# A hybrid encoder trunk step: attention steps in another order, and a second place for the output products

## The edit

`schedule()` makes another list, and three things around it follow.

- The exponential and the combination become steps of their own (`exp`, `comb`), and so does the division (`div`, right behind its `pv`).
- In the sample's units: where the next two units have one map each, the scores of the unit two ahead stand between the first and the second transpose group, and the value products of the unit before between the second and the third. The exponential for those scores stands behind the last group.
- The output transposes (`ytr`) stand ahead of that unit's own transposes, behind the next unit's scores, in place of at the unit's end.
- The output products have three places in place of one: banks 2 and 3 (as before), banks 4 and 5 for the second and fourth tile of the order, and banks 0 and 1 for the last but one, whose products stand behind all units. Narrow tiles' odd score slot moves from bank 4 to bank 1. `rows` comes one or two units after the last product of its tile, and the next tile's products are held back only where they share its place.

```diff
--- before.py
+++ after.py
@@ -89,6 +89,8 @@
 FIRST_PROJ = 3
 QUOTA = {0: 3, 1: 3, 2: 3, 3: 3, 4: 2, 5: 2, 6: 1}
 YTR = 2
+NARROW_MIX = (1, 3)
+NARROW_END = 7
 LAST_ROWS = [("tm", "cv", 3), ("tm", "cv", 4)]
@@ -118,6 +120,16 @@
 def proj_steps(t):
     return KT if t == SAMPLE else 2 * KT
+
+
+def mix_place(n):
+
+    return 1 if n in NARROW_MIX else 2 if n == NT - 2 else 0
+
+
+def same_place(n):
+
+    return [m for m in range(n) if mix_place(m) == mix_place(n)]
 def schedule():
@@ -127,49 +139,76 @@
     waiting = []
     finish = []
     hold = [FIRST[ORDER.index(SAMPLE) + 1] + FIRST_PROJ]
-
-    def qk(i):
-        return [("qk", i, m) for m in range(maps_of(i))]
+    begun = [0]
+
+    def scores(i):
+
+        new = []
+        if begun[0] <= i < len(units):
+            begun[0] = i + 1
+            if i:
+                new.append(("comb", i - 1))
+            for m in range(maps_of(i)):
+                new += [("qk", i, m), ("exp", i, m)]
+        return new
     def take(i, most):
         new = []
         while waiting and most and i >= hold[0]:
-            n, q = waiting.pop(0)
+            n, q = waiting[0]
+            if n >= NT - 2 and i < len(units):
+                break
+            waiting.pop(0)
             new.append(("proj", n, q))
             most -= 1
             if q == proj_steps(ORDER[n]) - 1:
                 new.append(("square", n))
-                finish.append(n)
-                hold[0] = i + 2
+                late = 1 if width(units[min(i, len(units) - 1)][0]) > BANK else 2
+                finish.append((i + late, n))
+                if mix_place(n + 1) == mix_place(n):
+                    hold[0] = i + late + 1
         return new
-    steps += qk(0) + LAST_ROWS
+    steps += scores(0) + LAST_ROWS
     for i, (t, kind, h) in enumerate(units):
         nk = -(-width(t) // P)
         groups = [("tr", i, g) for g in range(-(-nk // 4))]
-        nxt = qk(i + 1) if i + 1 < len(units) else []
-        rows_now = [("rows", finish.pop(0))] if finish else []
+        rows_now = [("rows", finish.pop(0)[1])] if finish and finish[0][0] <= i else []
         quota = QUOTA.get(t, 0)
-        pv = [("pv", i - 1)] if i else []
-        steps += nxt[:1]
+        pv = [("pv", i - 1), ("div", i - 1)] if i else []
+        n = NTH[i]
+        ytr = []
+        if i - FIRST[n] == YTR and n:
+            ytr = [("ytr", n - 1)]
+        nxt = scores(i + 1)
+        if not nxt:
+            nxt = [("comb", i)]
         if len(groups) == 1:
-            steps += take(i, 1) + pv + rows_now + nxt[1:] + take(i, quota - 1) + groups
+            steps += nxt[:3] + take(i, 1) + pv + rows_now + nxt[3:] + ytr + take(i, quota - 1) + groups
+        elif t == SAMPLE or (False and kind == "B"):
+
+            steps += nxt
+            steps += rows_now + ytr + take(i, 1) + groups[:1]
+            ahead = []
+            if i + 2 < len(units) and maps_of(i + 1) == maps_of(i + 2) == 1:
+                ahead = [("qk", i + 2, 0), ("exp", i + 2, 0)]
+                begun[0] = i + 3
+            steps += ahead[:1] + take(i, quota - 1) + (groups[1:2] + pv if ahead else pv + groups[1:2])
+            steps += groups[2:] + ahead[1:]
         else:
-            steps += rows_now + nxt[1:] + take(i, 1) + groups[:1] + take(i, quota - 1) + pv + groups[1:]
-        n = NTH[i]
-        if i - FIRST[n] == YTR and n:
-            steps.append(("ytr", n - 1))
+            steps += rows_now + nxt + ytr + take(i, 1) + groups[:1] + take(i, quota - 1) + pv + groups[1:]
+        if ytr:
             waiting += [(n - 1, q) for q in range(proj_steps(ORDER[n - 1]))]
     last = len(units)
     hold[0] = last
-    steps.append(("pv", last - 1))
-    steps += [("rows", n) for n in finish]
+    steps += [("pv", last - 1), ("div", last - 1)]
+    steps += [("rows", n) for _, n in finish]
     while waiting:
         hold[0] = last
         new = take(last, 2 * KT)
-        steps += new + ([("rows", new[-1][1])] if new[-1][0] == "square" else [])
-    steps.append(("ytr", NT - 1))
+        steps += new + ([("rows", new[-1][1])] if new[-1][0] == "square" and new[-1][1] < NT - 2 else [])
+    steps += [("ytr", NT - 1), ("rows", NT - 2)]
     waiting += [(NT - 1, q) for q in range(proj_steps(ORDER[-1]))]
     hold[0] = last
     new = take(last, 2 * KT)
@@ -391,7 +430,8 @@
         tbank = ps[:, 6 * BANK:7 * BANK]
         obank = ps[:, 7 * BANK:7 * BANK + 2 * DC]
-        mixb = ps[:, 2 * BANK:4 * BANK].rearrange("p (s b) -> p s b", s=2)
+        banks = ps[:, :].rearrange("p (s b) -> p s b", b=BANK)
+        mixbs = [banks[:, 2:4, :], banks[:, 4:6, :], banks[:, 0:2, :]]
         SEMS = []
@@ -494,7 +534,7 @@
         def on_slot(key, w=3 * BANK, r=P):
             slot = slot_ap[SLOT[key] % 2][0:r, :]
             if ATT[key[1]][0] != SAMPLE and SLOT[key] % 2:
-                slot = slot[:, BANK:]
+                slot = slot[:, BANK:] if width(ATT[key[1]][0]) > BANK else ps[0:r, BANK:2 * BANK]
             return slot[:, 0:min(w, slot.shape[1])]
         def wait_filled(eng, key):
@@ -1130,7 +1170,7 @@
                     act.wait_ge(sel_ready, len(SCORED))
                     nmap = 0
                     for s in STEPS:
-                        if s[0] == "qk":
+                        if s[0] == "exp":
                             i, m = s[1], s[2]
                             r, w = P, width(ATT[i][0])
                             c = nmap % 4
@@ -1138,9 +1178,9 @@
                             if i >= 2:
                                 last = TJOB[("tr", i - 2, groups_of(i - 2) - 1)]
                                 act.wait_ge(t_filled, last + 1)
-                            ins = nc.scalar.activation(ex[2 * (i % 2) + m][0:r, 0:w], on_slot(s, w, r), ACT.Exp,
+                            ins = nc.scalar.activation(ex[2 * (i % 2) + m][0:r, 0:w], on_slot(("qk", i, m), w, r), ACT.Exp,
                                                        bias=negm[0:r, c:c + 1], accum_out=den[0:r, c:c + 1])
-                            drains(ins, s)
+                            drains(ins, ("qk", i, m))
                             nmap += 1
                         elif s[0] == "tm":
                             rows_out(s[1], s[2])
@@ -1160,6 +1200,7 @@
                             n = s[1]
                             r = rows(ORDER[n])
                             act.wait_ge(mix_filled, n + 1)
+                            mixb = mixbs[mix_place(n)]
                             if n >= 1:
                                 act.wait_ge(sso_ready, n)
                             if n >= 2:
@@ -1446,8 +1487,6 @@
                             i, m = s[1], s[2]
                             r, w = P, width(ATT[i][0])
                             c = nmap % 4
-                            if m == 0 and i >= 1:
-                                combine(dve, link, i - 1, first[i - 1])
                             wait_filled(dve, s)
                             if nmap >= 4:
                                 wait_drained(dve, MAPS[nmap - 4])
@@ -1455,18 +1494,16 @@
                                .then_inc(negm_ready, 1)
                             nmap += 1
                         elif s[0] == "tr":
-                            i, g = s[1], s[2]
-                            if g == 0 and i == len(ATT) - 1:
-                                combine(dve, link, i, first[i])
-                            if ATT[i][1] == "B":
-                                evac_pT(dve, vec.tensor_copy, i, g)
-                            if g == 0 and i >= 1:
-                                divide(dve, i - 1, link)
-                        elif s[0] == "pv" and s[1] == len(ATT) - 1:
+                            if ATT[s[1]][1] == "B":
+                                evac_pT(dve, vec.tensor_copy, s[1], s[2])
+                        elif s[0] == "comb":
+                            combine(dve, link, s[1], first[s[1]])
+                        elif s[0] == "div":
                             divide(dve, s[1], link)
                         elif s[0] == "rows":
                             n = s[1]
                             r = rows(ORDER[n])
+                            mixb = mixbs[mix_place(n)]
                             dve.wait_ge(rso_ready, n + 1)
                             if n == 0:
                                 dve.wait_ge(gpost_in, 16)
@@ -1669,6 +1706,9 @@
                                 seen_sample = True
                             wait_free(s)
                             n = NTH[i]
+                            if h == 0 and m == 0 and n == NARROW_END:
+                                pe.wait_ge(mix_drained, NARROW_MIX[-1] + 1)
+                                wait_drained(pe, MAPS[SLOT[s] - 1])
                             if h == 0 and m == 0:
                                 if t == SAMPLE:
                                     pe.wait_ge(qs_ready, 1 if kind == "C" else 2)
@@ -1750,13 +1790,17 @@
                             n, part = s[1], s[2]
```

(16 more changed lines are left out.)

## The program it belongs to

```python
def layer(x, p, conv_buf, h0, past, lam_init):
    xn = rmsnorm(x, p['norm_pre'])
    proj = jnp.einsum('bld,de->ble', xn, p['w_in'])
    ...
    # B: 4 heads, softmax over the top-k keys that an indexer selects
    s = jnp.where(valid[:, :, None, :], s, -jnp.inf)
    p = jax.nn.softmax(s, axis=-1).astype(v.dtype)
    y_b = jnp.einsum('bqhk,bqkhd->bqhd', p, v_sel)
    ...
    # C: 4 heads, two softmax maps each
    p = jax.nn.softmax(s, axis=-1)
    attn = (p[:, :, 0] - lam * p[:, :, 1]).astype(v.dtype)
    o = jnp.einsum('bhqk,bkhe->bqhe', attn, v)
    y_c = rmsnorm(o, subln) * (1.0 - lam_init)
    ...
    mix = jnp.einsum('ble,ed->bld', jnp.concatenate([y_a, y_b, y_c], axis=-1), p['w_out'])
    x = x + rmsnorm(mix, p['norm_post'])
```

## Baseline

| | |
|---|---|
| time, median of 3 runs | 1717.11 us (1715.88 to 1722.72) |
| profiled execution | 1713.17 us, span 1711.4 us |
| TensorE matmuls busy | 1579.6 us (92% of the span) |
| VectorE busy | 1130.6 us (66%) |
| ScalarE busy | 626.8 us (37%) |
| GpSimd busy | 425.3 us (25%) |
| mean granted TensorE clock | 0.973 |

### Profiler output for the unedited kernel

The page is one execution under the profiler, slowest core; times in us unless marked ns, Lnnn a source line. Parts: engine busy times, 40 slices in busy tenths (PEclk is TensorE's granted clock), DMA queues, the critical chain, the costliest instruction groups (busy, mean ns, idle before and its releaser), DMA issues. The chain is left out here.

```text
span 1711.4 us, 21022 instructions
## 1 busy us (share of the span) xinstructions
PE 1579.6 (92%) x7276; PEld 1083.2 (63%) x7298; DVE 1130.6 (66%) x2456; ACT 626.8 (37%) x1227; POOL 425.3 (25%) x540
## 2 busy tenths in 40 slices
PE   6999999999988889999859999999999888899996
PEld 3566566688876755567435665666888667555663
DVE  3478999948963655465134789999589646545550
ACT  2285520228143333333022756202280433333330
POOL 2001621520020344342120016205200213444411
PEclk9999999999998999999979999999999999999999
DMA  5100001321050311110151000013210503111101
GB/s 175 53 25 25 25 25 50 100 76 35 1 185 4 113 38 58 40 38 32 49 187 53 25 25 25 25 50 99 65 47 0 183 6 117 42 52 37 51 24 56
DMA packets 39177, 99.19 MB, mean 58 GB/s; under 512 B 8672, under 2 KB 27616, under 8 KB 34720
## 3 DMA queue, kind: packets, MB, share of 16 engines
q1 hardware_dynamic: 39072, 97.85, 17.3%
HBM read 66.84 MB, written 18.14 MB: 50 GB/s over the span
## 5 line engine op out<-in xcount | busy, mean ns | idle before, releaser
L1551 PE MATMUL ps<-r_xn,r_w 128*128 128x384 f32 (+1 forms) x1728 | 555.3, 473 | 12.3 <-DVE r_xn L1218 7.5
L1551 PEld LDWEIGHTS ps<-r_xn,r_w 128*128 128x128 f32 x1728 | 326.0, 191 | 195.7 <-issue 18.5
L1319 DVE TENSOR_SCALAR_CACHE_REDUCE r_ix<-r_sc,smi 128x768 bf16<-128x768 f32 (+6 forms) x380 | 342.0, 962 | 2.2
L1141 ACT ACTIVATE r_sc<-ps,sm 128x1024 f32<-128x1024 f32 (+8 forms) x204 | 155.7, 764 | 346.4 <-DVE sm L1454 339.2
L1454 DVE TENSOR_REDUCE sm<-ps 128x1 f32<-128x1024 f32 (+8 forms) x204 | 157.2, 784 | 121.8 <-PE ps L1699 52.1
L1627 PE MATMUL ps<-r_w,r_xn 128*128 128x256 f32 x1024 | 223.4, 380 | 0.0
L1627 PEld LDWEIGHTS ps<-r_w,r_xn 128*128 128x128 f32 x1024 | 193.9, 190 | 27.3 <-issue 1.0
L1736 PEld LDWEIGHTS ps<-r_vg,r_w 128*128 128x128 f32 (+1 forms) x1176 | 149.9, 194 | 52.9 <-issue 25.4
L1736 PE MATMUL ps<-r_vg,r_w 128*128 128x64 f32 (+1 forms) x1176 | 151.9, 274 | 6.3 <-DVE r_w L613 3.0
L1717 PE MATMUL ps<-ident,r_sc 128*128 128x128 f32 (+1 forms) x684 | 118.0, 282 | 39.1 <-ACT r_w L570 28.1
L1775 PE MATMUL ps<-r_xn,r_ag 128*128 128x512 f32 x256 | 137.5, 644 | 14.4 <-DVE r_res L1481 11.4
(11 more groups left out here) (244 smaller groups left out, 2068.5 us busy)
## 6 DMA issues: line engine op xcount, KB each, us to landing
r_w<-w_in SPq DMA_DIRECT2D x28, 1024.0 KB, 4.9
r_xn<-w_out SPq DMA_DIRECT2D x2, 4096.0 KB, 13.5
y<-r_res SPq DMA_DIRECT2D x16, 512.0 KB, 2.9
r_vg<-x SPq DMA_DIRECT2D x8, 512.0 KB, 9.9
r_xn<-ckT SPq DMA_DIRECT2D x2, 2048.0 KB, 8.3
r_xn<-vcache SPq DMA_DIRECT2D x2, 2048.0 KB, 13.8
o_v<-r_vg SPq DMA_DIRECT2D x4, 1024.0 KB, 11.1
r_sc<-x SPq DMA_DIRECT2D x8, 512.0 KB, 4.9
```

The source lines that it names most:

```text
L1141: ins = nc.scalar.activation(ex[2 * (i % 2) + m][0:r, 0:w], on_slot(s, w, r), ACT.Exp, bias=negm[0:r, c:c + 1], accum_out=den[0:r, c:c + 1])
L1319: ins = vec.tensor_scalar(unsel[t][0:rows(t), :], sc[t][0:rows(t), :], b, None, op, ALU.add, accum_out=cnt[0:rows(t), c:c + 1])
L1551: ins = nc.tensor.matmul(on_ring(key, cn), w[:, k, P * s:P * (s + 1)], xnT[:, k, c0:c0 + cn], start=(k == 0), stop=(k == KT - 1))
```

## Measured

The kernel now needs 1.8% more time.

The changed kernel takes 1747.49 us (median of 4, 1743.07 to 1747.88) against 1716.49 us (median of 4, 1708.98 to 1722.72): 1.0182 of the time before, 95% interval 1.0145 to 1.0218. It is 31 us slower, where 1702 us was forecast.

The account below looks back on a forecast made before the run. TensorE was taken to set the time in the attention stages; only waits could shorten. 3 + 5.4 + 1.7 = 10 us per layer, 20 for both, less 5 for waits that move: likeliest 1702 us, range 1691 to 1713.

Parts of the forecast that it names:

- With two places the waits inside the narrow tiles go, 5.4 us per layer: Output products in narrow tiles: a second place removes their waits for VectorE's read, 8.5 us less the last one's 3.07.
- The output transposes in front hand a wait of the same size to the transposes behind them: zero: Attention stages: output transposes lose their 3.8 us wait, but the transposes behind take one of the same size; gain zero.
- other side: Output copy behind two exponentials on ScalarE: transposes could wait 2 us more in eight tiles per layer, clock could fall; 32 us lost.
- Of 5.8 us of waits in the sample units 3 are saved per layer: Sample units: scores and value products fill gaps before later transpose groups, but the next unit's first group takes a wait.
- At the layer's end 3.07 us become about 1.4: Last tile's products wait for the ScalarE copy ending at 834.94, not VectorE's read starting at 835.47; 1.7 us saved.
- Nothing is counted for the clock: Eight matmuls after the last wait took 6.58 us, later eights 3.60; shorter waits may give clock back, none counted.

## Afterwards

### Why the prediction was wrong

**The main cause.** The change was slower, 1.0182 of the time before, because it lets its output products (the multiplications by W_out, spread over the units of the next tile) go too early. Once a tile's output is transposed and its place in PSUM is free, they wait for nobody, and they stand between steps that do wait. The second and third PSUM places let them run without a pause, so that 48 product steps, in place of 35, went into the tiles of 128 and 256 keys, and two units each at the start of the 384-, 512- and 640-key tiles and four in the last tile had none. Holding the products back as before, with everything else changed, took 1709.48 us: 38 us less than 1747.49. Holding back only those of the 384- and 512-key tiles took 1728.23 us, with the same amount of products in the last three tiles and 20.4 us less time there, both layers together. These two runs show that the early products are the cause. How they cost is read from the traces, and the shares of the parts are not shown.

**How it costs.** In the last three tiles TensorE's idle time rose from 5.1 to 17.1 us in the first layer and to 21.2 in the second; which waits these are stands in the profile. The changed kernel, 708 to 840 us:

```profile
PE ps L1757 <- ACT r_vg L1197: 5.5, 3, 2.3
PE ps L1757 <- DVE r_sc L637: 4.7, 2, 2.8
PE ps L1757 <- ACT r_w L610: 3.9, 3, 2.4
```

The kernel before, 708 to 820 us:

```profile
PE ps L1717 <- DVE r_w L570: 2.2, 2, 1.1
PE ps L1746 <- ACT r_w L570: 1.5, 3, 0.7
PE ps L1717 <- ACT r_w L570: 0.9, 2, 0.5
```

Transposes wait for the copies of the group before and for the combination of the two maps. Two things lengthen these waits. First, a product or two no longer stand in front of them. Second, other engines' work stands in front of what they wait for. The squares (ScalarE) and the read (VectorE) follow a tile's last product. In the 640- and 768-key tiles they fell in units of B before the change, which have one map and whose copies are VectorE's. Now they fall in units of C. In the 640-key tile the wait of 2.35 us at 755.50 ends with a copy that stood behind 1.2 us of squares, and the wait of 1.90 us at 760.59 with a combination that stood behind the read:

```profile
753.86 1.02 ACT L1219 ACTIVATE r_w<-ps 128x1024 bf16<-128x1024 f32 x1
...
756.05 1.28 DVE L1518 SCALAR_TENSOR_TENSOR r_res<-ps,sm,r_ix 128x1024 f32<-128x1024 f32 x1 [2.58 <-POOL sm L979]
...
757.81 2.64 DVE L637 SCALAR_TENSOR_TENSOR r_sc<-r_sc,sm 128x640 f32<-128x640 f32 x1
```

That combination took 2.64 us and the one before it 0.89. GpSimd's residual addition, which the read releases, ran beside it (2.35 us from 757.41 on). In the 768-key tile the same pair gave a combination of 2.75 us and a wait of 2.77, in the second layer waits of 3.28 and 4.19. With the products of the 384- and 512-key tiles held back no combination in the 640- and 768-key tiles took longer than 1.1 us. Every run that held the products back moved the squares and the read along with them, so what the missing products cost and what the squares and reads cost in units of C stays open.

Then the clock. In the three tiles of the first layer the granted clock was 1.00 before and 0.84, 0.82 and 0.87 after, so that for about a third of the time TensorE ran at 1.2 GHz and not at 2.4; in the second layer it was 0.96, 0.92 and 0.92. Over the kernel the same 7276 matmuls were busy for 17.9 us more, and TensorE was idle for 17 us more: the loss is half waits and half clock.

The Trainium skill, "TensorE: Matmul & The Clock Gate", section "Why this matters for your kernels", warns against idle gaps between bursts of matmuls, since the clock falls back after them. The trace agrees that it falls after gaps, and shows that they need not be long: in the first layer's 640-key tile the granted clock was 0.50 from 755.4 to 758.6 us, right behind the wait of 2.35 us, and again from 762.2 to 775.6, shortly behind the one of 1.90 us and through one of 1.07.

**Step by step.**

- *With two places the waits inside the narrow tiles go, 5.4 us per layer.* The waits did go: idle time ahead of the products fell from 8.5 to 1.7 us, the last one's 1.35 included. The prediction's failing step is that it stopped there. It took the products for consumers of a resource and not for the cover of other waits, so it never asked which units would lose them. This term was booked as a gain of 11 us for both layers; letting the products go early costs 35 to 38 us. The waits go without early products too: with the products held back as before and the three places kept, idle time ahead of them was 2.1 us. With products and output transposes both put back, the kernel took 1701.7 us, 0.9921 of the time before, and most of its gain lies in the narrow tiles (92.9 us for the 128- to 384-key tiles in each layer, against 100.4 and 97.0). What the places alone are worth there no run shows, since the sample's order was changed as well. The Trainium skill, "Perfetto Trace Analysis", section "Matmuls", says that independent groups of matmuls should rotate through PSUM banks, so that the emptying of one overlaps the next; the trace agrees for the products' own waits, and the total went the other way for the reason above.
- *The output transposes in front hand a wait of the same size to the transposes behind them: zero.* The wait did move to the transposes behind, but not at the same size. It was 3.8 us per layer ahead of them and became 11.4 and 12.8 us behind them (7.3 and 7.5 with the products held back). Putting the output transposes back gave 10.4 us, and 7.8 us with the products held back. The copy stands on ScalarE behind the next unit's exponentials, as the prediction's "other side" had it: 

```profile
720.86 0.69 ACT L1181 ACTIVATE r_sc<-ps,sm 128x512 f32<-128x512 f32 x1 [2.08 <-DVE sm L1493]
...
721.54 0.59 ACT L1197 ACTIVATE r_vg<-ps 128x512 f32<-128x512 f32 x1
```

  That other side was priced at 32 us and about 1729 us; its mechanism is real and worth a quarter to a third of that, and a slower kernel had been given a chance of 0.08. The kernel became slower mainly for a reason that the prediction did not name.
- *Of 5.8 us of waits in the sample units 3 are saved per layer.* The waits moved rather than went: idle time in the sample tile was 7.9 and 8.3 us, against 8.3 and 8.1. (The waits ahead of the second and third groups of those four units add up to 5.2 us in the trace before.) Yet taking this order away from the changed kernel cost 11.5 us; the output transposes in front then made a 2.72 us wait in each layer, where the new order has 0.98 in the first, and the sample tile took 4.5 and 6.2 us longer. What the order is worth in the kernel before alone was not run.
- *At the layer's end 3.07 us become about 1.4.* Right: 1.35 us. The eight matmuls behind it took 3.67 us and not 6.58 in the first layer; in the second they had taken 3.70 before the change too. Two product steps more stand there, 1.7 us, as much as the wait gained.
- *Nothing is counted for the clock.* It was half of what was lost. The sum was made of waits alone, and a sum of waits in a kernel where short gaps pull the clock down is half a sum.

### What to carry to other kernels

Work that waits for nobody is cover for the work that does. Before a change lets it start earlier, count it unit by unit in both schedules and look for units that end up with none, above all several in a row: here nine steps in each layer, put back from one narrow tile into the two wide ones behind it, gave 20 us. Look as well at what follows that work on the other engines, and in which units it will now fall. A second buffer removes a wait, and it also removes a pause that was rationing the cover; keep the buffer and ration by hand, which here turned 1.0182 into 0.9991 with one edit and into 0.9921 with two.

### What was not expected of the hardware

TensorE's clock fell to the 1.2 GHz level in tiles where no single wait was longer than 2.8 us: in the first layer the mean granted clock was 0.84 in the changed kernel's 512-key tile and 0.82 in its 640-key tile, the longest wait in the latter 2.35 us. With waits of at most 1.1 us in the same tiles the kernel before kept 1.00. Moving a wait of a few us can be worth more than its length: without the new order of the sample's units, the output transposes in front still there, the sample tiles of the two layers had 4.1 us more idle time, and the kernel took 11.5 us longer. And a combination on VectorE took 2.64 us in place of 0.89 while GpSimd's 2.35-us addition ran beside it.
